# Own scratch for the sample items, and one step for the second prompt item and the sample item

**Profiler page.** The page is one execution under the profiler, slowest core; times in us unless marked ns, Lnnn a source line. Parts: engine busy times, 40 slices in busy tenths (PEclk is TensorE's granted clock), DMA queues, the critical chain, the costliest instruction groups (busy, mean ns, idle before and its releaser), DMA issues.

```text
span 1079.6 us, 15990 instructions; the slowest of 8 cores (1058.8 to 1079.6 us)
## 1 busy us (share of the span) xinstructions
PE 812.3 (75%) x5171; PEld 406.4 (38%) x5171; DVE 514.8 (48%) x966; ACT 429.2 (40%) x767; POOL 225.5 (21%) x268
## 2 busy tenths in 40 slices
PE   0368587888647999789576877777777299988987
PEld 0267233333313444333266533333333144443333
DVE  0156376677611223354443567777774032334454
ACT  0363357656611221343372355555554012223332
POOL 2233122222221221000143322222222112200000
PEclk9998799999977999899798899988888699998999
DMA  8924945545299876123344754343433968801321
GB/s 157 124 53 41 117 49 51 54 45 56 23 150 123 78 78 61 59 78 98 122 104 42 109 53 45 39 41 39 42 36 47 166 66 79 78 1 59 117 69 59
DMA packets 168061, 78.46 MB, mean 73 GB/s; under 512 B 153750, under 2 KB 156454, under 8 KB 167980
## 3 DMA queue, kind: packets, MB, share of 16 engines
q0 software_dynamic: 158928, 48.80, 44.0%
q1 hardware_dynamic: 9052, 28.64, 8.6%
HBM read 117.03 MB, written 9.19 MB: 117 GB/s over the span
## 4 chain that ended last, share of the span: by engine, by line
PE 54%; DMA 11%; issue 10%; DVE 10%; ACT 9%; SPq 5%; POOL 2%; DVEq 0%; ACTq 0%; POOLq 0%
PE psA L394 30%; DMA ring<-w_branch_sg 6%; PE psA L739 6%; PE psA L800 6%; SPq L111 5%; PE psA L454 4%; DVE S L571 2%; ACT S L772 2%; DMA pb<-pin 1%; DMA ring<-w_in 1%; DVE S L670 1%; DVE R L612 1%; ACT R L602 1%; DVE S L668 1%; ACT R L594 1%
## 5 line engine op out<-in xcount | busy, mean ns | idle before, releaser
L394 PE MATMUL psA<-hT,ring 128*128 128x512 bf16 (+1 forms) x1920 | 388.2, 358 | 81.8 <-DVE S L670 64.3
L394 PEld LDWEIGHTS psA<-hT,ring 128*128 128x128 bf16 x1920 | 168.0, 102 | 291.9 <-issue 134.1
L111 POOL DMA_DIRECT2D ring<-w_in x80 | 71.3, 901 | 208.4 <-PE psA L394 146.9
L711 ACT ACTIVATE S<-psA,hb 128x512 f32<-128x512 f32 (+1 forms) x40 | 24.5, 612 | 198.3 <-PE psA L394 198.2
L713 DVE SCALAR_TENSOR_TENSOR S<-S,psA 128x512 f32<-128x512 f32 (+1 forms) x40 | 23.7, 593 | 160.0 <-PE psA L394 160.0
L394 PE MATMUL psA<-ysg,ring 128*128 128x512 bf16 (+1 forms) x320 | 67.0, 354 | 41.9 <-DMA ring<-w_branch_sg 41.9
L454 PE MATMUL psA<-ring,hT 128*128 128x128 bf16 (+1 forms) x1088 | 72.2, 233 | 13.0 <-DMA ring<-w_in 13.0
L571 DVE SCALAR_TENSOR_TENSOR S<-R,pv,S 128x512 f32<-128x512 f32 x96 | 71.9, 749 | 6.9
L454 PEld LDWEIGHTS psA<-ring,hT 128*128 128x128 bf16 (+1 forms) x1088 | 69.8, 106 | 13.7 <-issue 13.5
L394 PE MATMUL psA<-ylru,ring 128*128 128x512 bf16 (+1 forms) x320 | 67.9, 358 | 9.3 <-DVE fin_p L619 9.3
L739 PE MATMUL psA<-R 128*128 128x512 bf16 (+1 forms) x272 | 65.6, 397 | 0.2 <-ACT S L712 0.2
(11 more groups left out here) (150 smaller groups left out, 1172.8 us busy)
## 6 DMA issues: line engine op xcount, KB each, us to landing
ring<-w_in POOLq DMA_DIRECT2D x80, 256.0 KB, 5.4
xt<-xin SPq DMA_DIRECT2D x32, 512.0 KB, 4.8
ring<-w_merge POOLq DMA_DIRECT2D x32, 256.0 KB, 5.1
yout<-S SPq DMA_DIRECT2D x16, 512.0 KB, 3.0
ring<-w_branch_sg POOLq DMA_DIRECT2D x16, 256.0 KB, 7.0
ring<-w_branch_lru POOLq DMA_DIRECT2D x16, 256.0 KB, 7.7
R<-w_out POOLq DMA_DIRECT2D x2, 2048.0 KB, 17.3
R<-w_ple_gate POOLq DMA_DIRECT2D x2, 2048.0 KB, 29.6
```

The lines of the kernel that those rows point to most:

```text
L111: ins = self.eng[e].dma_start(out=out, in_=in_)
L394: i = mm(psA[:, bank, 0:n], lhsT=ring[:, slot, k, :], rhs=src[:, k, l0:l0 + n], start=(k == 0), stop=(k == KC - 1))
L711: ACT(lambda: act(out=ta, in_=psA[:, ba_, 0:n], func=AF.Tanh, scale=0.5, bias=HBMA(c)), r=["hb"], w=[f"ps/{ba_}", f"SC/ta{gp}"])
```

**Starting point.**

- time, median of 2 runs: 1088.56 us (1088.26 to 1088.87)
- the profiled execution: 1080.66 us, span 1079.6 us on the slowest core
- TensorE matmuls (PE) busy: 812.3 us, 75% of the span
- VectorE (DVE) busy: 514.8 us, 48%
- ScalarE (ACT) busy: 429.2 us, 40%
- GpSimd (POOL) busy: 225.5 us, 21%
- idle of PE ahead of the projections (L394, psA<-hT,ring): 81.8 us, of it 64.3 us until DVE's L670

**Reference program.**

```python
proj = rms_norm(x, norm_pre) @ w_in
u, v, g_sg, x_lru, g_lru = split(proj)              # 1024 columns each
z = rms_norm(v)                                     # per head group
y_sg = u * (W_s @ z + b_s) * silu(g_sg)             # branch A, chunks of 128 tokens
xc = causal_conv(x_lru, width=4)                    # branch B
r, i = sigmoid(xc @ wa + ba), sigmoid(xc @ wx + bx) # blocks of 128 channels
a = exp(-8 * softplus(-lam) * r)
h_t = a * h_(t-1) + sqrt(1 - a**2) * i * xc
y_lru = h * silu(g_lru)
merged = sig_a * (y_sg @ w_branch_sg) + sig_b * (y_lru @ w_branch_lru)
x = x + rms_norm(merged @ w_out)                    # then a gated per-layer embedding
```

**Patch.** In the second pass the sample items get scratch of their own in unused words of S, under keys of their own, and the product `p_s` is held twice, by the parity of the chunk. Prompt items take their scratch set by the group's number, not the item's. The loop goes over steps: a sample item joins the step of the prompt item before it, so a chunk has two steps in both passes. Within a step all `b_s1` come first, then all `a_item`, then all `b_s2` of the step before. The first pass has no sample items, and its order stays as it was.

```diff
-        p_s = sb("p_s", [128, 64], F32)
+        p_s = sb("p_s", [128, 2, 64], F32)
...
-                gp = idx % 2
+                gp = gi % 2 if kind == "p" else "S"
...
+                else:
+                    d["xc"] = S[:, 6656:6720]; d["tr"] = S[:, 6720:6784]; d["ti"] = S[:, 6784:6848]; d["tg"] = S[:, 6848:6912]
+                    d["xcb"] = bfview(S, 6912, [64])
...
-                    d["ka"], d["kw"], d["kix"], d["kp"] = "a_s", "w_s", "ix_s", "p_s"
+                    d["ka"], d["kw"], d["kix"], d["kp"] = "a_s", "w_s", "ix_s", f"p_s{par}"
...
+                else:
+                    sgt = S[:, 6944:7008]
+                    pu = S[:, 7008:7072]
...
-            for j in range(len(items) + 1):
-                if j < len(items):
-                    b_s1(j)
+            steps = []
+            for idx, (c_, g_) in enumerate(items):
+                if groups[g_][2] == "s":
+                    steps[-1].append(idx)
+                else:
+                    steps.append([idx])
+            for j in range(len(steps) + 1):
+                if j < len(steps):
+                    for idx in steps[j]:
+                        b_s1(idx)
                 if j >= 1:
-                    a_item(j - 1)
-                    b_s2(j - 1)
-                    cj, gj = items[j - 1]
+                    for idx in steps[j - 1]:
+                        a_item(idx)
+                    for idx in steps[j - 1]:
+                        b_s2(idx)
+                    cj, gj = items[steps[j - 1][0]]
                     if gj == 0 and cj >= 1:
                         b_e2(cj - 1)
             b_e2(KC - 1)
```

More of the change, by code:

```diff
@@ L522, in b_views @@
                 par = c % 2
-                gp = idx % 2
+                gp = gi % 2 if kind == "p" else "S"
                 d = dict(c=c, gi=gi, l0=l0, n=n, kind=kind, par=par, gp=gp)
-                d["xc"] = Sv(gp)[:, 0:n]; d["tr"] = Sv(2 + gp)[:, 0:n]; d["ti"] = Sv(4 + gp)[:, 0:n]; d["tg"] = Sv(6 + gp)[:, 0:n]
-                d["xcb"] = bfview(S, 4096 + gp * 256, [512])[:, 0:n]
+                if kind == "p":
+                    d["xc"] = Sv(gp)[:, 0:n]; d["tr"] = Sv(2 + gp)[:, 0:n]; d["ti"] = Sv(4 + gp)[:, 0:n]; d["tg"] = Sv(6 + gp)[:, 0:n]
+                    d["xcb"] = bfview(S, 4096 + gp * 256, [512])[:, 0:n]
+                else:
+                    d["xc"] = S[:, 6656:6720]; d["tr"] = S[:, 6720:6784]; d["ti"] = S[:, 6784:6848]; d["tg"] = S[:, 6848:6912]
+                    d["xcb"] = bfview(S, 6912, [64])
                 d["kx"], d["ktr"], d["kti"], d["ktg"], d["kxb"] = f"SB/xc{gp}", f"SB/tr{gp}", f"SB/ti{gp}", f"SB/tg{gp}", f"SB/xcb{gp}"
@@ L533, in b_views @@
                 else:
-                    d["a"], d["w"], d["ix"], d["p"] = a_s[:, :, 1:5], w_s[:, :, 1:5], ix_s[:, :], p_s[:, :]
-                    d["ka"], d["kw"], d["kix"], d["kp"] = "a_s", "w_s", "ix_s", "p_s"
+                    d["a"], d["w"], d["ix"], d["p"] = a_s[:, :, 1:5], w_s[:, :, 1:5], ix_s[:, :], p_s[:, par, :]
+                    d["ka"], d["kw"], d["kix"], d["kp"] = "a_s", "w_s", "ix_s", f"p_s{par}"
                     d["v3"] = lambda ap: ap.rearrange("p (q t) -> p q t", t=4)
@@ L630, in _f @@
                         tt(out=ylru[:, c, 1024:1088].rearrange("p (q t) -> p q t", t=4), in0=h_s[:, :, 1:5],
-                           in1=p_s[:, :].rearrange("p (q t) -> p q t", t=4), op=ALU.mult)
+                           in1=p_s[:, par, :].rearrange("p (q t) -> p q t", t=4), op=ALU.mult)
                         return nc.vector.tensor_copy(out=fin_s[:, c, 48:64], in_=h_s[:, :, 4])
-                    DVE(_f, r=["h_s", "p_s"], w=[f"ylru/s{c}", "fin_s"])
+                    DVE(_f, r=["h_s", f"p_s{par}"], w=[f"ylru/s{c}", "fin_s"])
             zb = bfview(R1, 0, [9, 1024])
@@ L664, in a_item @@
                 PE(_f, r=["ones_b", "bias", "WT", "WTs"] + zkeys, w=[f"ps/{bs}"])
-                sgt = S[:, 4608 + gp * 512:4608 + gp * 512 + n]
-                pu = S[:, 5632 + gp * 512:5632 + gp * 512 + n]
+                if kind == "p":
+                    sgt = S[:, 4608 + gp * 512:4608 + gp * 512 + n]
+                    pu = S[:, 5632 + gp * 512:5632 + gp * 512 + n]
+                else:
+                    sgt = S[:, 6944:7008]
+                    pu = S[:, 7008:7072]
                 ACT(lambda: act(out=sgt, in_=psA[:, bg, 0:n], func=AF.Tanh, scale=0.5), w=[f"ps/{bg}", f"SB/sgt{gp}"])
```

**Forecast.** No engine full; a cycle of waits sets the second pass's pace: 9.7 + 18.5 = 28.2 us per channel against 26.9 us, over eight channels some 10 us slower. Forecast 1098 us, between 1080 and 1113 us.

**Outcome.** Change in run time: +1.2%.

The changed kernel takes 1097.01 us (median of 11 runs) where the kernel before, on the same chip, takes 1086.22 us (10 runs): a ratio of 1.0117, 95% interval 1.0085 to 1.0149. The medians are of all executions and differ by 10.8 us; the ratio compares the means of those executions in which no half of the chip ran at a lowered clock, 1098.2 and 1085.5 us, which differ by 12.7 us. It is a small loss that is clear of the noise.

What follows compares the result with a forecast made beforehand.

Steps and rivals of the forecast that it cites:

- The new cycle: Second pass's channel loop: ScalarE's stretch, then VectorE's unbroken work, 9.7 + 18.5 = 28.2 us per channel against 26.9 us.
- ScalarE's chain: Second pass, gates' first activation to next channel's L569: 8.5 us with square root and two table loads, plus 1.2 us for the sample.
- VectorE's whole work: Second pass, per channel: convolution and gating 5.4 us, sample's convolution 1.65, scan and finish 6.2, next channel's first item about 5.2.
- the rotation of the six PSUM banks: Second prompt item's first gate bank must be released by its own L670, so its gates start after VectorE's whole step.
- strongest way to no loss: Second prompt item's gates, or the square root, get ahead of VectorE's gating by 2.5 us: cycle 25.7 us, time 1079 us.
- the sum: Second pass, per channel: 9.7 us of ScalarE plus 18.5 us of VectorE, 28.2 us, 1.3 us more than before.
- the slow restarts of TensorE: After a 3.43 us wait for a PSUM bank, TensorE's matmuls need 6.54 us, half of that delay a lower clock.
- one hand-over less: Two steps per channel instead of three remove one exposed hand-over between the engines, and with it the slow restart.

**Why the prediction was right.**

**The outcome.** The forecast was 1098 us, about 10 us above the 1088.56 us then known of the kernel before; measured were 1097.01 us, and by the ratio of 1.0117 a loss of 12.7 us. That 1098 and 1097 lie so close is partly luck, since the loss came out larger and the kernel before was measured again at 1086.22 us. The main cause is the joining of the steps: with the sample's own scratch but three steps per chunk the kernel took 1073.12 us, 0.9 per cent less than before, and with the steps joined 1.2 per cent more. Per chunk of 128 channels that is 26.94 us before, 25.41 us with the scratch alone, and 28.94 us with both. The scratch gives 1.5 us and the joined steps take 3.5 us.

**The new cycle.** The prediction said that ScalarE's chain, from the second prompt item's gates to the activation that VectorE needs next, and then VectorE's whole work would stand one behind the other: 9.7 and 18.5 us. The trace shows 9.72 us (718.71 to 728.43), in which ScalarE never waits, and 18.7 us (728.43 to the end of branch A's second product at 747.12). The next gate matmul starts 0.15 us later, and its activation 0.68 us after that (747.95). This is why the sign was right. VectorE's work did not grow, but per chunk it now waits 6.3 us for one tanh, where the kernel with three steps and the same scratch waits 2.7 us (13.5 us in five chunks). In three steps the table load and the square root run beside VectorE's convolution of the next item; in two steps that convolution is already done.

**The banks.** The prediction put the late start of the gates down to the rotation of the six PSUM banks. That wait is there (3.75 and 4.10 us in front of the gate matmul), but taking it away does not take away what joining costs. With the gates in two banks of their own and two steps, a chunk still took 27.23 us; with the same banks and three steps 23.04 us. The freed banks gave 1.7 us in two steps and 2.4 us in three, while joining cost 4.2 us with free gate banks. In two steps the next projections still wait there for a bank that VectorE's last product releases, after which TensorE runs at a mean granted clock of 0.61 for 7 us. The prediction's strongest way to no loss, gates or root early enough for a chunk of 25.7 us, was not reached by either alone: with the prompt item's gates ahead of the sample's branch A a chunk took 27.48 us, with the root put late 27.97 us.

**Where the sum was short.** Per chunk the sum was 28.2 us, 1.3 us above the kernel before; measured were 28.94 us, 2.0 us above it. The sum had no term between VectorE's last product and the next gate activation, where the trace shows 0.83 us (747.12 to 747.95), and VectorE's work was 0.2 us longer; with 9.72 and 18.7 us that makes 29.24 us in this chunk. The prediction then counted eight chunks. From the first of GpSimd's products to the eighth the kernel before takes 187.23 us and the changed kernel 199.20 us: these 12.0 us are nearly the whole loss, and they arise in six of the seven intervals, while the last took 25.48 us before and 25.42 us now. So a loss per chunk that was too small and a count that was too large partly made up for each other.

Two more points were misjudged. The sum counted nothing for the scratch, although in the kernel before ScalarE waited 2.2 us per chunk for the sample's product only because the scratch was shared; with scratch of its own the old order of three steps is 1.5 us shorter, so the joined order gives away more than the difference to the kernel before shows. And the prediction expected that the slow restarts of TensorE would go with one hand-over less: TensorE's mean clock in these chunks fell instead, from 0.90 to 0.85. It was right that this matters little here, since only the gate matmul of TensorE's work lies in the cycle: between 728.43 and 747.12 VectorE never waits for TensorE.

**What stays open.** In the changed kernel VectorE's wait of 6.3 us is ScalarE's chain: in the five chunks ScalarE works from the prompt item's gates to the tanh without a wait in the trace, so TensorE's clock adds nothing to that wait. With the gates in banks of their own and two steps it is another matter, since there ScalarE waited 1.20 us for TensorE ahead of that tanh. How the 4.2 us that joining costs in that kernel divide between the order of the work, the bank that the projections still wait for, and the clock was not separated. Nor was it measured what the late root would gain if GpSimd's product did not hold VectorE up: it took 3.1 us per chunk of VectorE's wait away, and 2.1 us came back as VectorE's busy time.

**What to carry to other kernels.**

Fewer and larger steps in a software pipeline are no gain in themselves: count which engine has work left while the slowest chain of another runs. Here the sample's step of its own let a table load and the root run while VectorE convolved the next prompt item. When a change has two parts, price each against the kernel before: the scratch alone was a gain that the new order hid. The other thing to count is the distance between allocations in a rotation of banks, since a reordering changes what each bank waits for; the best kernel here, 2.6 per cent faster than the one before, had own scratch, three steps and two banks of its own for the gates.

**What the runs showed of the hardware.**

VectorE stood still behind GpSimd's product. The sample's product L596, 128x64, took 1.85 us in the kernel before, when it ran beside GpSimd's product of 2.35 us; in the changed kernel, where GpSimd idles at that time, it took 0.23 us. This is most of the 11.2 us that VectorE works less there. In the kernel with the late square root a copy of three elements per partition took 2.31 us beside the product, and otherwise 0.16 us. A VectorE instruction that reads one operand from PSUM was not held up: one of 64 columns, started 0.11 us after GpSimd's product, took 0.21 us in the kernel with own gate banks and three steps. Three rows of that kernel's timeline:

```profile
702.51 2.41 POOL L614 TENSOR_TENSOR R<-R 128x1024 f32<-128x1024 f32 x1 [2.97 <-ACT w_s L613]
702.62 0.21 DVE L681 SCALAR_TENSOR_TENSOR S<-S,psA 128x64 f32<-128x64 f32 x1
...
703.47 1.53 DVE L605 SCALAR_TENSOR_TENSOR ix_s<-S 128x64 f32<-128x64 f32 x1
```

The Trainium skill, in "SBUF — State Buffer", section "Who interferes with whom", says that a VectorE instruction with two SBUF inputs contends with a GpSimd instruction that reads SBUF, and that the second to be issued fully blocks. By that rule, the trace agrees: L605 reads two operands from SBUF and ends at 705.00, as GpSimd's product does at 704.92, while L681 with one SBUF input passes. The copy reads one operand, so this sentence does not cover it; that it waited is shown by its row alone.

In the kernel before, TensorE's granted clock was 0.57 in the mean for the 6.35 us after the wait of 3.43 us, so mostly at the lower of its two levels (1.2 GHz, 0.50), and 1.00 from 758.74 us on, when it had been at work without a long wait since 751.05 us. Here a wait cost more than its length: 24 matmuls, of them eight narrow ones, took 6.54 us, where 24 wide ones took 5.34 us at a clock of 1.00, after a wait of 1.62 us. The three stretches (PE, PEld, DVE, ACT and POOL busy, clock, DMA share, GB/s):

```profile
740.74:746.00 5.26, 5.26 (x24) 2.25 (x24) 2.35 (x3) 2.66 (x3) 1.93 (x1) 1.00 0.25 25
751.05:757.40 6.35, 6.35 (x24) 2.45 (x24) 5.91 (x13) 0.52 (x2) 0.88 (x1) 0.57 0.65 63
758.74:762.70 3.96, 3.96 (x33) 1.95 (x31) 2.99 (x8) 3.77 (x6) 0.00 (x0) 1.00 0.02 6
```
